# A second PSUM bank for one unit's transposes, and another unit's transposes one step later

**Trace summary.** One profiled execution on the slowest core, in us unless ns is written; L12 is line 12 of the kernel. 1 busy time (PEld: TensorE's weight loads), 2 busy tenths in 40 slices (PEclk: granted clock), 3 DMA queues, 4 the chain that ended last, 5 costly groups with the idle time before them and its releaser, 6 DMA issues.

```text
span 722.3 us, 9017 instructions
## 1 busy us (share of the span) xinstructions
PE 689.3 (95%) x3282; PEld 571.8 (79%) x3282; DVE 317.3 (44%) x515; ACT 303.0 (42%) x573; POOL 321.3 (44%) x150
## 2 busy tenths in 40 slices
PE   5999999999989799999999989999999999999995
PEld 4888887888868688888888778787778888888884
DVE  6947021980793443353433584776753110100113
ACT  6723132221125444564554475556664141322333
POOL 3654443344423223323433325554676275464630
PEclk9999999999999989999999998999999999999999
DMA  8542222232222103212212323111111842232215
GB/s 286 213 131 103 89 87 88 98 106 88 91 84 81 66 30 117 74 72 88 87 59 88 118 69 106 59 61 57 59 57 60 323 144 88 87 115 88 88 44 218
DMA packets 21588, 73.47 MB, mean 102 GB/s; under 512 B 2352, under 2 KB 2480, under 8 KB 21424
## 3 DMA queue, kind: packets, MB, share of 16 engines
q1 hardware_dynamic: 18144, 66.07, 26.1%
q10 hardware_dynamic: 3408, 6.90, 2.7%
HBM read 68.77 MB, written 4.19 MB: 101 GB/s over the span
## 4 chain that ended last, share of the span: by engine, by line
PE 83%; DVE 11%; ACT 3%; issue 1%; DMA 1%; DVEq 0%; SPq 0%; ACTq 0%
PE bank L942 25%; PE bank L946 25%; PE bank L945 25%; DVE t L629 2%; DVE t L808 2%; PE bank L1039 1%; PE bank L1138 1%; PE bank L1027 1%; DVE pb L849 1%; PE bank L1026 1%; DVE mixed L758 1%; DVE st_b L841 1%; DMA xs<-x_t 1%; DVE ptb_lo L854 1%; PE bank L1128 1%
## 5 line engine op out<-in xcount | busy, mean ns | idle before, releaser
L244 POOL TENSOR_TENSOR w_lo<-w_raw,w_hi 128x1024 fp32r<-128x1024 f32 x109 | 266.2, 2445 | 332.4 <-ACT w_hi L317 331.5
L942 PE MATMUL bank<-x_hi,w_hi 128*128 128x512 f32 x520 | 206.6, 397 | 2.9 <-DVE t L629 2.9
L317 ACT ACTIVATE w_hi<-w_raw 128x1024 fp32r<-128x1024 f32 x110 | 116.1, 1058 | 210.5 <-PE bank L942 193.8
L946 PE MATMUL bank<-x_lo,w_hi 128*128 128x512 f32 x520 | 204.2, 393 | 0.0
L945 PE MATMUL bank<-x_hi,w_lo 128*128 128x512 f32 x520 | 203.9, 392 | 0.0
L942 PEld LDWEIGHTS bank<-x_hi,w_hi 128*128 128x128 f32 x520 | 98.6, 190 | 23.7 <-DVE t L629 3.3
L946 PEld LDWEIGHTS bank<-x_lo,w_hi 128*128 128x128 f32 x520 | 98.5, 189 | 21.1
L945 PEld LDWEIGHTS bank<-x_hi,w_lo 128*128 128x128 f32 x520 | 98.7, 190 | 19.9 <-issue 0.5
L942 PE MATMUL bank<-w_hi,mx_hi 128*128 128x512 f32 x256 | 101.0, 394 | 0.0
L945 PE MATMUL bank<-w_hi,mx_lo 128*128 128x512 f32 x256 | 100.0, 391 | 0.0
L946 PE MATMUL bank<-w_lo,mx_hi 128*128 128x512 f32 x256 | 99.9, 390 | 0.0
(11 more groups left out here) (177 smaller groups left out, 921.3 us busy)
## 6 DMA issues: line engine op xcount, KB each, us to landing
w_raw<-w_stream SPq DMA_DIRECT2D x110, 512.0 KB, 3.2
xs<-x_t SPq DMA_DIRECT2D x8, 512.0 KB, 3.9
y<-x_nat ACTq DMA_DIRECT2D x4, 1024.0 KB, 8.9
out<-y SPq DMA_DIRECT2D x8, 512.0 KB, 3.6
fw<-final_w ACTq DMA_DIRECT2D x1, 1024.0 KB, 15.5
cos_b<-tables ACTq DMA_DIRECT2D x2, 256.0 KB, 3.1
sin_b<-tables ACTq DMA_DIRECT2D x2, 256.0 KB, 3.4
cos_r<-tables ACTq DMA_DIRECT2D x1, 256.0 KB, 3.4
```

Of the source, the lines that this page charges most:

```text
L244: pool.tensor_tensor(w_lo[:, s % HL, :], w_raw[:, s % RAW, :], w_hi[:, s % HL, :].bitcast(F32), ALU.subtract)\
L317: act.activation(w_hi[:, s % HL, :], w_raw[:, s % RAW, :], ACT.Copy).then_inc(w_hi_ready, 1)
L942: ins = pe.matmul(dst, ah, bh, start=start, stop=False)
L946: return pe.matmul(dst, ah, bl, start=False, stop=stop)
```

**Starting point.**

| | before |
|---|---|
| median of three runs | 722.42 us (722.26 to 723.71) |
| span of the profiled execution | 722.3 us |
| TensorE matmuls busy | 689.3 us, 95% |
| VectorE busy | 317.3 us, 44% |
| ScalarE busy | 303.0 us, 42% |
| GpSimd busy | 321.3 us, 44% |
| transposes of branch B waiting for the low half of another unit | 6.3 us in 11 waits |

**Task.**

```python
def mla_attention(q_nope, q_rope, k_nope, k_rope, v):
    ...
    def one_block(args):
        qn, qr, blk = args
        s = (jnp.einsum('bqhd,bkhd->bhqk', qn, k_nope)
             + jnp.einsum('bqhd,bkd->bhqk', qr, k_rope)).astype(jnp.float32) * scale
        q_chunk = (blk * Q_BLOCK + jnp.arange(Q_BLOCK)) // CHUNK
        allowed = k_chunk[None, :] <= q_chunk[:, None]
        s = jnp.where(allowed[None, None], s, MASK_VALUE)
        p = jax.nn.softmax(s, axis=-1)
        return jnp.einsum('bhqk,bkhd->bqhd', p.astype(v.dtype), v)
```

**Change tried.** The seventh unit's transposes (T6) go to bank 5 instead of bank 6. They wait for the eighth unit's exponential instead of the sixth unit's low half; the eighth unit's transposes (T7) wait for the sixth unit's low half instead of the seventh's; and the second unit's scores in the next pair wait for the seventh unit's low half, as they write bank 5. In the step list T3 changes places with the filler behind it, on all engines.

```diff
-B_STEPS = ("S0 F S1 L F S2 T0 F S3 T1 F S4 T2 F S5 T3 F S6 F V0 T4 S7 F T5 F T6 F T7 F").split()
+B_STEPS = ("S0 F S1 L F S2 T0 F S3 T1 F S4 T2 F S5 F T3 S6 F V0 T4 S7 F T5 F T6 F T7 F").split()
+
+T_BANK = (6, 6, 6, 6, 6, 6, 5, 6)
...
+        def turned(w):
+            u, n = w % 8, P * (w % 4 + 1)
+            return B[T_BANK[u]][:, 0:n]
...
-                act.activation(ptb_hi[:, 0:i + 1, P * i:P * i + P], B[6][:, 0:P * (i + 1)].rearrange("p (a b) -> p a b", a=i + 1),
+                act.activation(ptb_hi[:, 0:i + 1, P * i:P * i + P], turned(w).rearrange("p (a b) -> p a b", a=i + 1),
                                ACT.Copy).then_inc(b_pt_hi, 1)
...
-                dve.tensor_tensor(ptb_lo[:, 0:i + 1, P * i:P * i + P], B[6][:, 0:P * (i + 1)].rearrange("p (a b) -> p a b", a=i + 1),
+                dve.tensor_tensor(ptb_lo[:, 0:i + 1, P * i:P * i + P], turned(w).rearrange("p (a b) -> p a b", a=i + 1),
                                   ptb_hi[:, 0:i + 1, P * i:P * i + P].bitcast(F32), ALU.subtract).then_inc(b_pt_lo, 1)
...
                 pe.wait_ge(b_exp, w + 1)
+                if w % 8 == 1 and w > 1:
+                    pe.wait_ge(b_pt_lo, w - 1)
...
                 pe.wait_ge(b_probs, w + 1)
-                pe.wait_ge(b_pt_lo, w + 1)
+                if w % 8 == 7:
+                    pe.wait_ge(b_pt_lo, w)
+                elif w % 8 == 6:
+                    pe.wait_ge(b_exp, w + 4)
+                else:
+                    pe.wait_ge(b_pt_lo, w + 1)
                 for kt in range(w % 4 + 1):
-                    ins = pe.transpose(B[6][:, P * kt:P * kt + P], pb[:, w % 4, P * kt:P * kt + P], ident[:, :])
+                    ins = pe.transpose(turned(w)[:, P * kt:P * kt + P], pb[:, w % 4, P * kt:P * kt + P], ident[:, :])
                 ins.then_inc(b_turned, 1)
```

**Estimate beforehand.** The prediction took TensorE as the busy engine in branch B, with the query tile's chain setting each next pair's first score. From 722.42 us, 1.35 us lost less 0.50 us won gave about 723.2 us, 8 in 10 between 721.8 and 724.3.

**After the run.** The kernel needs nearly the same time, 0.46% more.

The changed kernel took 726.61 us (median of 4 runs, 725.57 to 727.0) against 723.01 us for the kernel before (4 runs, 722.26 to 723.71): a ratio of 1.0046, 95% interval 1.0033 to 1.006. Timed a second time beside the kernel before, it took 726.64 us against 723.78 us, 1.0043 (1.0027 to 1.0059). It is slower by over 0.2%, and the time lies above the range of the prediction. The prediction reckoned from 722.42 us, the median of three runs of the kernel before; a fourth run makes it 723.01 us.

The account below looks back on a forecast made before the run.

Parts of the forecast that it names:

- The waits of the seventh and eighth unit's transposes go: Branch B, three pairs with a following pair: 0.81 us of transposes' waits go, but TensorE waits at the next first score instead.
- The moved step makes VectorE late by 0.45 us in each of three pairs: Branch B: ScalarE's weight split goes first, delaying VectorE's low half, the query tile's chain and next first score; 1.35 us lost.
- The last pair wins 0.50 us: Last pair of branch B, with no next query tile: the fourth unit's transposes lose their 0.50 us wait behind a filler.
- Sum: 1.35 us lost less 0.50 us won, about 723.2 us.: Whole kernel: 722.42 + 1.35 - 0.50, about 723.2 us; within 0.2% had chance 0.65, slower by over 0.2% 0.26.
- The strongest way to the other side, 719.5 us: Branch B: weight split not in the way, query tile's chain shortens; wins 3 x 0.81 and 0.50 us. Faster by over 0.2%: 0.09.
- The range, 721.8 to 724.3 us.: Whole kernel's time: 8 in 10 between these bounds, around a predicted 723.2 us.

**Why the prediction was wrong.**

The main cause of the slower time: TensorE's clock fell to its lower level behind a wait of 2.19 us ahead of the last pair, and the work from that pair's first score to its second took 5.05 us instead of 3.53 us (a mean granted clock of 0.66 instead of 1.00). With useless matmuls put into that wait alone, the clock stayed up (3.52 us), and the kernel took 724.41 us against 723.65 us for the kernel before; with the waits ahead of the second and third pair filled and this one left idle, the clock fell again (5.06 us), and it took 725.11 us against 723.78 us. Neither half of the change did it alone: with the second bank alone the wait was 1.91 us, with the moved step alone 1.42 and 0.55 us with matmuls between, and both times the stretch took 3.53 us. Next to this 1.5 us, the later first scores cost 1.2 us, and the last pair gave back 0.7 us.

- *The waits of the seventh and eighth unit's transposes go, and come back as one wait of the next pair's first score, because that score needs the low half of the next query tile from GpSimd.* Right. The transposes' waits fell from 6.3 us to 2.6 us, and the first scores waited 1.31, 1.36 and 2.19 us for GpSimd. With the second bank alone the kernel took 723.6 us against 723.65 us: nothing won.
- *The moved step makes VectorE late by 0.45 us in each of three pairs, 1.35 us in sum, and the chain of the query tile with it.* Right in its mechanism and somewhat too large: the first scores came 0.46, 0.35 and 0.40 us later, 1.21 us in sum.
- *The last pair wins 0.50 us, the wait of the fourth unit's transposes.* Right about the wait, somewhat too small as a sum: from the first unit's transposes on, the last pair won 0.68 us, of which I followed up only this wait. With the moved step alone, the later scores and this gain together made branch B 0.45 us longer.
- *Sum: 1.35 us lost less 0.50 us won, about 723.2 us.* This is the step that failed. It counted waits, took the speed of the work between them as given, and so put a fall of the clock at nothing; that term measured 1.5 us, about three times what the other terms make together (1.21 us lost less 0.68 us won, 0.53 us). As written, the terms add up to 723.27 us, which makes no difference. At the end of the third pair the trace of the kernel before shows waits of 1.11 and 0.54 us with a filler (matmuls of another projection) between them; after the change it shows 2.19 us without a break. I took the second pair's 0.26 and 0.55 us for all three pairs and so did not see how long the third gap would be.
- *The strongest way to the other side, 719.5 us, by a query tile that gets ready earlier.* Nothing of it was seen: with the second bank alone the first scores stood within 0.03 us of where they had stood before, and in every run with the moved step they came later.
- *The range, 721.8 to 724.3 us.* It had no room for a change of clock. The traces show about 2.0 us lost in branch B; the medians lie 3.6 and 2.9 us apart in two timings. The rest is the mix of executions: each kernel's times fall into three groups about 1.2 us apart, and compared group by group the changed kernel is 1.9 to 2.1 us slower. Why more runs of the changed kernel lay in the highest group (8 of 11, against 13 of 53) is not shown; with the waits ahead of the second and third pair filled, which leaves all code ahead of branch B as it is, it was 2 of 12.

On the clock, the Trainium skill (TensorE: Matmul & The Clock Gate, Part 1) says that start to start of back-to-back matmuls of 512 columns is 426.7 ns while the array is cold, at 1.2 GHz; the trace agrees, with 0.43 us in the slow stretch.

**What to carry to other kernels.**

Before a wait is taken away, look for the next thing that the instruction behind it needs, and for what sets the time of that: here it was a chain through VectorE, ScalarE and GpSimd that the change didn't shorten, and its other half made longer. On TensorE, count not only how much idle time a change leaves but how it lies: 2.19 us in one piece ahead of the last pair cost the clock here, 1.42 and 0.55 us with matmuls between them did not, nor did 1.91 us in one piece. Where such a wait can't be taken away, matmuls whose result nothing reads can stand in it: here eight of 512 columns took the branch from 123.54 to 122.00 us. And read each repetition of a loop by itself, since the odd one (here the third pair, where one VectorE addition took 1.96 us, and 1.97 us in the kernel before, instead of the 0.68 us of the second pair) can be the one that decides.

**What the runs showed of the hardware that I had not expected.**

Ahead of the last pair the clock did not fall in the wait itself. After the 2.19 us of idle time, matmuls from 523.82 to 524.76 us still ran at the upper level; the lower one held from about 525 to 528 us, while TensorE was busy throughout. Behind a longer wait, 4.09 us ahead of 253.05 us in the kernel before, the clock had fallen before TensorE began again (0.50 from 252 to 253 us). Ahead of the last pair waits of 2.19 us (twice) and 2.23 us were followed by such a stretch, a wait of 1.91 us and a pair of 1.42 and 0.55 us were not.

The length of a wait doesn't decide alone, though. The profile of the changed kernel has another wait of 2.23 us, for VectorE, long before branch B:

```profile
215.06 0.30 PE L1032 MATMUL bank<-ks_hi,qs 128*128 128x128 f32 x1 [2.23 <-DVE qs L756]
```

Behind it the granted clock stayed at 1.00 (215 to 223 us). A little earlier, where the two kernels are the same, TensorE waits 2.88 us in both and starts again at 205.63 us before and 205.73 us after the change. The stretch that follows, in the view by stretches (the third number from the end is the granted clock), in the kernel before:

```profile
205.00:220.00 15.00, 13.80 (x57) 11.11 (x58) 11.31 (x11) 5.16 (x13) 5.26 (x2) 0.89 0.20 70
```

The same stretch in the profile of the changed kernel:

```profile
205.00:220.00 15.00, 12.04 (x56) 9.82 (x57) 11.43 (x11) 5.14 (x11) 5.35 (x2) 1.00 0.20 70
```

With the same wait ahead of it, the mean granted clock was 0.89 in one execution and 1.00 in the other; seven of the eight profiles of this case show the fall there, with 0.76 from 205 to 212 us. One profile can't tell how often a given gap costs the clock. For the gap ahead of the last pair, each of the three profiles with about 2.2 us shows the fall, and so, it seems, does every timed execution: the mean granted clock over the whole kernel was 0.982 or 0.985 in all 11 of the changed kernel and all 12 with this gap left idle, and 0.986 or 0.988 in all 53 of the kernel before and all 36 with either half alone or this gap filled. With all three gaps filled it was 0.985 to 0.988. The slow stretch accounts for an estimated 0.002 of such a mean (0.34 less clock over 5.05 us of 724 us).
